# Split-precision projections in two passes, an odd mixer fed without its norm's factor, a final norm by blocks

### What does this kernel compute?

```python
def _rmsnorm(x, g):
    xf = x.astype(jnp.float32)
    y = xf * lax.rsqrt(jnp.mean(xf * xf, axis=-1, keepdims=True) + EPS)
    return (y * g.astype(jnp.float32)).astype(x.dtype)

def second_block(...):
    h = x
    for layer in range(DEPTH_2):
        hn = _rmsnorm(h, attn_norm[layer])
        if layer % 2 == 0:
            mix = _even_mixer(hn, ...)
        else:
            mix = _odd_mixer(hn, o_w_qkv[i], o_sinks[i], o_w_out[i], swa_slopes)
        h = h + mix
        h = h + _swiglu(_rmsnorm(h, ffn_norm[layer]), f_w_gate_up[layer], f_w_down[layer])
    return _rmsnorm(h, final_norm)

def _odd_mixer(h, w_qkv, sinks, w_out, swa_slopes):
    qkv = h @ w_qkv
    ...                      # 16 query heads, 2 key/value heads of 64, window 128
    return _swa_sink_attention(q, k, v, sinks, swa_slopes) @ w_out
```

### What does the change do?

Projections go through a chunk in passes. Where the input is long there, the first pass makes the two products with the high weights for all rows and pieces of the chunk, and the second the products with the low weights; TensorE waits for the low weights between the two. Where the input is only just made, there are three passes: high by high, low weights by high input, high weights by low input, and the low input is waited for in the third. Two fill products at the start are gone. The odd mixer transposes the tokens as they are; the factor goes onto the keys and queries (VectorE, by a row of factors) and onto the values (ScalarE, by a factor for each partition). The low split of the last chunk loaded ahead in a feed-forward moves from behind its last step to ahead of it. The final norm makes its factor block by block; the first block is written by VectorE, the second by ScalarE from tokens that VectorE has multiplied by the gain.

```diff
             def split_chunk(item, c, high, done, size=CHUNK_SIZE, behind=2):
                 split_pairs.append((item, c, high, done, size, behind))
-                pe.wait_ge(S("w_split"), len(split_pairs))
+                pe.wait_ge(S("w_high"), len(split_pairs))
+
+            def passes(ready):
+                orders = [[PARTS[0]], [PARTS[2]], [PARTS[1]]] if ready else [PARTS[0:2], [PARTS[2]]]
+                for n, parts in enumerate(orders):
+                    if n == 1:
+                        pe.wait_ge(S("w_split"), len(split_pairs))
+                    yield n, parts, n == len(orders) - 1
+
+            def await_input(ready, n, i):
+                if ready and n != 1:
+                    pe.wait_ge(*ready(i, "hi" if n == 0 else "lo"))

             def split_unit(name, item, pair, high, x, halves=(0, 1), bank=None, ready=None, behind=2):
...
-                for half in halves:
-                    for k in range(KD):
-                        if ready and half == 0 and k % 2 == 0:
-                            pe.wait_ge(*ready(k // 2))
-                        for n, (wp, xp) in enumerate(PARTS):
-                            last = mm(...)
+                for n, parts, end in passes(ready):
+                    for half in halves:
+                        for k in range(KD):
+                            if half == 0 and k % 2 == 0:
+                                await_input(ready, n, k // 2)
+                            for wp, xp in parts:
+                                last = mm(...)
# tokens_half and value_unit: the same order, passes outside, blocks and k inside;
# tokens_half hands a bank over in the last pass
...
             def split_ready(no):
-                return lambda i: (S("h_split"), 4 * no + i + 1)
+                return lambda i, part: (S("h_high" if part == "hi" else "h_split"), 4 * no + i + 1)
...
             give(last, "ab_rows")
-            idle_products(2, 7)
             project_tokens("gm_v", [("gm_v", 0), ("gm_v", 1)])
...
             ffn("ffn0", 0)
-            spread("att1", tm(11))
+            for i in range(4):
+                turn_piece("att1", 1, i, None)
...
             split_unit("qS0", ("o_in", 0), 0, page_high[6], x)
+            pe.wait_ge(*V("norm_rstd", 6))
+            o = take("att1_rows")
+            for b in range(NB):
+                last = mm(o[:, b * P:(b + 1) * P], rstd[:, b:b + 1].broadcast_to([P, P]), ident, True, True)
+            give(last, "att1_rows")
...
# ScalarE
-            token_rstd(5, residual_ready(1))
+            ready = residual_ready(1)
+            token_squares(ready, (0, 1))
             spread_high("att1", page_part[8], "att1")
+            token_rstd(5, ready, (2, 3))
...                    # keys and queries are no longer evacuated here
+                act(page(11)[:, T + b * P:T + (b + 1) * P], v[:, b * P:(b + 1) * P], ACT.Identity, "vS" if b else None,
+                    scale=rstd[:, b:b + 1])
...
             ffn("ffn1", 1)
-            token_rstd(7, residual_ready(3))
+            use_tables("ln_exp")
+            ready = residual_ready(3)
+            for b in range(NB):
+                token_squares(ready, (0, 1, 2) if b == 0 else (3,))
+                st.settle()
+                act(rstd[:, b:b + 1], squares[:, 1, b:b + 1], ACT.Ln, scale=1.0 / D, bias=part_mean[:, b:b + 1])
+                st.settle()
+                act(rstd[:, b:b + 1], rstd[:, b:b + 1], ACT.Exp, "norm_rstd", scale=-0.5)
+            st.settle()
+            for half in range(2):
+                act_e.wait_ge(*V("final_gained", half + 1))
+                act(piece(tm(11), 2 * half + 1), piece(tm(9), 2 * half + 1), ACT.Copy, "final_second", scale=rstd[:, 1:2])
# VectorE, feed-forward
                 if next_pairs:
-                    split_low(next_pairs - 1)
+                    split_low(next_pairs)
                 one(21, LayerSteps(layer))
-                if next_pairs:
-                    split_low(next_pairs)
# VectorE, odd mixer
-            token_scale("att1", 5)
             spread_low("att1", page_part[8], page_part[9], "att1")
             split_low(MIXER_PAIRS + 16)
+            v = await_full(ve, "att1_rows")
+            do(ve.tensor_copy(odd_rstd_rows, v[:, 0:T]), "att1_rows")
+            settle()
+            v = await_full(ve, "kS")
+            do(ve.tensor_tensor(page(11)[:, 0:T], v[:, 0:T], odd_rstd_rows, ALU.mult), "kS")
+            def queries_out(n):
+                v = await_full(ve, f"qS{n}")
+                do(ve.scalar_tensor_tensor(two_heads(page(2)[:, n * 512:(n + 1) * 512]), two_heads(v), DIL_SCALE,
+                                           bc(odd_rstd_rows, 1, [P, 2, T]), ALU.mult, ALU.mult), f"qS{n}")
+                settle()
+                ve.sem_inc(S("qS_ready"), 1)
...
# VectorE, end
-            for n in range(4):
-                g = page(10)[:, n // NB * HALF:(n // NB + 1) * HALF]
-                do(ve.scalar_tensor_tensor(piece(tm(11), n), piece(tm(0), n), rstd[:, n % NB:n % NB + 1], g, ALU.mult, ALU.mult),
-                   "final_tokens")
+            for half in range(2):
+                do(ve.scalar_tensor_tensor(piece(tm(11), 2 * half), piece(tm(0), 2 * half), rstd[:, 0:1], gain(half), ALU.mult, ALU.mult),
+                   "final_first")
```

More of the change, by code:

```diff
@@ L57 @@
 NEG = -1e30
-NORMS = ("ln_in", "ln1", "ln2", "att0", "att1", "final")
+NORMS = ("ln_in", "ln1", "ln2", "att0", "final")
 SECTIONS = {"mla": HEADS, "dil": HEADS, "swa": SWA_HEADS}
@@ L297, in build @@
         rstd_rows = page(2)[:, 3 * T:4 * T]
+        odd_rstd_rows = page(11)[:, 2 * T:3 * T]
         hidden = page(12)[:, 2 * T:5 * T].rearrange("p (r t) -> p r t", t=T)
@@ L446, in split_unit @@
                 w = {"hi": high.rearrange("p (k c) -> p k c", c=256), "lo": chunk_of(slot_low[slot_no(item_no[item])], pair)}
-                for half in halves:
-                    for k in range(KD):
-                        if ready and half == 0 and k % 2 == 0:
-                            pe.wait_ge(*ready(k // 2))
-                        for n, (wp, xp) in enumerate(PARTS):
-                            last = mm(o[:, half * T:(half + 1) * T], w[wp][:, k, half * P:(half + 1) * P],
-                                      x[xp][:, k, :], k == 0 and n == 0, k == KD - 1 and n == 2)
+                for n, parts, end in passes(ready):
[4 more added lines that the diff above has]
+                            for wp, xp in parts:
+                                last = mm(o[:, half * T:(half + 1) * T], w[wp][:, k, half * P:(half + 1) * P], x[xp][:, k, :],
+                                          half + k + n == 0 and xp == "hi", end and k == KD - 1)
                 if 1 in halves:
@@ L478, in tokens_half @@
                      "lo": chunk_of(slot_low[slot_no(item_no[item])], c, width, size)}
[L479 to L489, removed]
+                for n, parts, end in passes(ready if i == 0 else None):
+                    for b in blocks:
+                        o = take(names[b], banks[b]) if c == 0 and n == 0 else bank_of(names[b])
+                        for k4 in range(KD // 2):
+                            k = c * KD // 2 + k4
+                            if b == 0 and k % 2 == 0:
+                                await_input(ready if i == 0 else None, n, k // 2)
+                            for wp, xp in parts:
+                                last = mm(o[:, 0:width], x[xp][:, k, b * P:(b + 1) * P], w[wp][:, k4, :],
+                                          k + n == 0 and xp == "hi", end and k == KD - 1)
+                        if c and end:
+                            give(last, names[b])
                 if 1 in blocks:
@@ L508, in value_unit @@
                 w = {"hi": high.rearrange("p (k c) -> p k c", c=256), "lo": chunk_of(slot_low[slot_no(item_no[item])], c)}
[L509 to L513, removed]
+                for n, parts, end in passes(None):
+                    for b in blocks:
+                        for k in range(KD):
+                            for wp, xp in parts:
+                                last = mm(o[:, b * T:(b + 1) * T], x[xp][:, k, b * P:(b + 1) * P], w[wp][:, k, :],
+                                          b + k + n == 0 and xp == "hi", end and k == KD - 1)
                 if 1 in blocks:
@@ L545, in spread_done, with ready @@
             def spread_done(nm):
-                def ready(i):
+                def ready(i, part="lo"):
                     b, n = place[f"{nm}_T{i}"]
@@ L1164, in late_fill @@
                     tokens_half("o_out", 0, ("o_out", 0), 0, page_high[3], y, split_ready(4), blocks=(i - 8,), banks=(2, 3), behind=3)
-            pe.wait_ge(*V("kvS_ready", 1))
-            attend(heads, late_fill, {2 * n: ("qS_ready", n + 1) for n in range(4)}, {0: ("kvS_ready", 2)})
+            attend(heads, late_fill, {2 * n: ("qS_ready", n + 1) for n in range(4)}, {0: ("vS_ready", 1)})
```

(36 more changed lines are left out.)

### What did one profiled run look like?

The page is one execution under the profiler, slowest core; times in us unless marked ns, Lnnn a source line. Parts: engine busy times, 40 slices in busy tenths (PEclk is TensorE's granted clock), DMA queues, the critical chain, the costliest instruction groups (busy, mean ns, idle before and its releaser), DMA issues.

```text
span 1467.6 us, 25889 instructions
## 1 busy us (share of the span) xinstructions
PE 1396.2 (95%) x11102; PEld 1142.9 (78%) x11102; DVE 703.1 (48%) x1084; ACT 544.7 (37%) x852; POOL 20.5 (1%) x15
## 2 busy tenths in 40 slices
PE   7999998999999999999999979989999988999997
PEld 5899997879766665665666548879999976899996
DVE  6675894546621111111111056866655658665564
ACT  3455764145211111111111144655433447643342
POOL 0000002200000000000000000000000000000000
PEclk9999998999999999999999989999999999999999
DMA  9434432015779999999999992235454621345420
GB/s 392 177 152 172 173 122 110 3 58 234 311 330 422 425 426 426 424 426 426 424 426 425 425 412 77 87 139 206 177 196 170 231 101 71 142 186 202 173 86 29
DMA packets 31473, 351.98 MB, mean 240 GB/s; under 512 B 3088, under 2 KB 3344, under 8 KB 4880
## 3 DMA queue, kind: packets, MB, share of 16 engines
q1 hardware_dynamic: 31232, 349.49, 59.1%
q10 hardware_dynamic: 144, 1.05, 0.2%
HBM read 349.48 MB, written 1.05 MB: 239 GB/s over the span
## 4 chain that ended last, share of the span: by engine, by line
PE 81%; DVE 9%; ACT 4%; DMA 3%; issue 2%; DVEq 0%; ACTq 0%
PE psum L433 79%; DMA ring<-in_w 3%; DVE slot_lo L1780 2%; ACT pages L1196 1%; PE psum L523 1%; ACT mix_hi L1220 1%; DVE pages L1960 1%; PE psum L821 1%; DVE pages L2392 0%; DVE tiny L1728 0%; DVE pages L2297 0%; DVE pages L2330 0%; ACT w_hi L1220 0%; ACT gu_hi L1547 0%; DVE pages L1811 0%
## 5 line engine op out<-in xcount | busy, mean ns | idle before, releaser
L433 PE MATMUL psum<-pages 64*64 64x64 f32 (+11 forms) x3280 | 315.3, 312 | 10.2 <-ACT pages L1196 3.5
L433 PEld LDWEIGHTS psum<-pages 128*64 128x64 f32 (+4 forms) x3280 | 225.1, 153 | 86.6 <-issue 46.3
L433 PE MATMUL psum<-ring,pages 128*64 128x256 f32 (+1 forms) x1556 | 210.2, 423 | 4.2 <-DMA ring<-in_w 4.2
L433 PE MATMUL psum<-x_hi,gu_hi 128*128 128x256 f32 x704 | 199.7, 284 | 0.1
L433 PE MATMUL psum<-x_lo,gu_hi 128*128 128x256 f32 x704 | 199.2, 283 | 0.0
L433 PE MATMUL psum<-x_hi,gu_lo 128*128 128x256 f32 x704 | 199.2, 283 | 0.0
L433 PEld LDWEIGHTS psum<-ring,pages 128*64 128x64 f32 x1556 | 111.1, 137 | 89.0 <-issue 40.5
L1780 DVE TENSOR_TENSOR slot_lo<-ring,mix_hi 128x2048 fp32r<-128x2048 f32 x44 | 101.7, 2314 | 78.9 <-ACT mix_hi L1220 78.8
L433 PEld LDWEIGHTS psum<-x_hi,gu_hi 128*128 128x128 f32 x704 | 134.9, 192 | 2.2 <-DVE x_lo L1767 0.5
L433 PEld LDWEIGHTS psum<-x_lo,gu_hi 128*128 128x128 f32 x704 | 134.9, 192 | 1.6
L433 PEld LDWEIGHTS psum<-x_hi,gu_lo 128*128 128x128 f32 x704 | 134.9, 192 | 0.0
(11 more groups left out here) (227 smaller groups left out, 2198.1 us busy)
## 6 DMA issues: line engine op xcount, KB each, us to landing
ring<-in_w SPq DMA_DIRECT2D x58, 2048.0 KB, 25.7
pages<-in_w SPq DMA_DIRECT2D x38, 2048.0 KB, 26.0
ring<-in_ffn SPq DMA_DIRECT2D x44, 1536.0 KB, 6.2
ring<-in_w_in SPq DMA_DIRECT2D x16, 2048.0 KB, 8.5
ring<-in_e_in SPq DMA_DIRECT2D x3, 2048.0 KB, 39.2
ring<-in_w_pa SPq DMA_DIRECT2D x2, 2048.0 KB, 7.8
ring<-in_w_pb SPq DMA_DIRECT2D x2, 2048.0 KB, 7.9
ring<-in_w_o SPq DMA_DIRECT2D x2, 2048.0 KB, 7.5
```

What stands on the lines that cost most here:

```text
L433: return pe.matmul(o, lhsT, rhs, start=start, stop=stop, skip_group_check=True)
```

### How fast was the old version?

| | |
|---|---|
| time, median of 3 (lowest, highest) | 1469.64 us (1467.89, 1470.36) |
| the profiled execution: time, span | 1469.37 us, 1467.6 us |
| granted TensorE clock, mean | 0.984 |
| TensorE matmul busy | 1396.2 us (95%) |
| TensorE weight load busy | 1142.9 us (78%) |
| VectorE busy | 703.1 us (48%) |
| ScalarE busy | 544.7 us (37%) |
| chain that ended last: TensorE, VectorE, ScalarE, DMA | 81%, 9%, 4%, 3% |

### Faster or slower?

Faster: a run takes 1.0% less time than it did.

The kernel after takes 1453.46 us (median of 4, 1453.04 to 1456.6) against 1470.0 us of the kernel before on the same chip (1467.89 to 1473.43). The medians are 16.5 us apart. The ratio worked out from all runs is 0.9895, with a 95% interval of 0.9883 to 0.9908, which is 15.4 us of 1470.0. The profiled execution has a span of 1451.7 us and a mean granted clock of 0.988.

What follows compares the result with a forecast made beforehand. TensorE was taken to bound the kernel where the change acts, so gains were limited to its split waits and adjacent path work: 2.3 + 6 + 4.5 + 1 + 1 + 0.7 = 15.5 us, less 3 us, giving 1457 us, range 1449 to 1464.

Steps and rivals of the forecast that it cites:

- The start, 2.3 us: First projection: TensorE can start when the high half is ready instead of waiting for VectorE's low half; 2.3 us gained.
- run while it waited anyway: Start of the kernel: the two fill products that go were run while TensorE waited anyway; no gain counted for them.
- The waits for low parts, "6 us of 9.5": TensorE's later waits for low inputs (5.5 us) and low weights (4.0 us): the new order should hide 6 us.
- The odd mixer, 4.5 and 1 us: Transposing the residual itself removes about 4.5 us of waiting for scaled tokens; 4.4 us at clock 0.66 give back about 1.
- The low split moved ahead of the last feed-forward step, 1 us: Taking the 2.20 us split from behind the last feed-forward step leaves about 1 us less before the residual.
- The end, 0.7 us: Final norm: four products of 0.75 us or less follow the factor; two blocks over two engines save about 0.7 us.
- The 3 us taken off: Deduction of 3 us for VectorE evacuating odd attention's keys and queries, and later hand-over of a token projection's block.
- the second reason: Token projections: a block is handed over later in its chunk; part of the 3 us deduction, with no size of its own.
- The rival: TensorE's earlier products only wait for VectorE's unchanged chains; later hand-over and VectorE work lengthen mixers about 5 us: 1475 us; slower 0.03.

### Why was the prediction right?

The forecast was 1457 us in a range of 1449 to 1464 us, and 1453.46 us was measured. Its direction and its main mechanism hold. That it came within 4 us is partly luck: the term for the waits was too small, while those for the odd mixer and for the end were too large.

The main cause is the order of the products. With that order alone the kernel took 1458.66 us against 1469.22 us; with every other part of the change but not that order it took 1466.95 us. TensorE starts on the high weights, and on the high part of a fresh input, while VectorE still makes the low part. TensorE's waits for low parts of weights and of fresh inputs were 9.5 us in the kernel before, and 1.4 us of waits for high parts are left.

The forecast began by saying that outside the experts TensorE idles only where a weight or an input has just been split into its two parts. That was wrong, though no term of its sum rests on it: the three waits that it counted (5.5, 4.0 and 5.4 us) are 14.9 us of TensorE's 71.4 us of idle time. Among the others in the kernel before are these (us in total, times, longest us), for the first tokens at the start and for the attentions' probabilities, at which the change does not aim:

```profile
PE psum L523 <- DVE pages L1801: 9.1, 1, 9.1
PE psum L523 <- DVE pages L2330: 6.2, 5, 2.6
```

- **The start, 2.3 us:** right, 2.4 us (20.00 to 17.60). But the step "run while it waited anyway", said of the two fill products, was only half of it. With the new order and the fill products left in, the first product started at 18.55, so their removal is worth 0.95 us of the start. With the old order and the fill products gone, the granted clock was 0.82 and then 0.70 behind the longer pause, and the work there came 1.6 us later than before. The 4.0 us of waits for low weights also hold 0.8 us of this start, so the sum counted those twice.
- **The waits for low parts, "6 us of 9.5":** too small. From the first product to the experts the kernel gained 7.9 us more (2.40 to 10.26 us ahead), and in the even mixer 3.8 us (10.05 to 13.87), 11.7 us together. The idle time alone was taken too low: 9.5 us of waits became 1.4 us. The term also left out the clock: when two fill products filled one wait of 2.13 us in the old kernel, so that only the standstill went, the clock in the next 3.5 us was 1.00 instead of 0.51 and the work behind came 1.4 us earlier. In the first mixer 5.4 us of waits and this 1.4 us are 6.8 of the 7.9 us; the rest was not traced. The prediction had such a term for the odd mixer and none here. The clock did not fall behind every wait (the last section has one of 2.20 us with 1.00 behind it). And the even mixer's 3.8 us are not all the change: its waits for low parts were only 1.9 us, and an execution of the same old code there was 2.4 us faster than the trace of before. Taking the passes from the fresh inputs cost 6.0 us, and taking them from the weights, with the fill products back, 9.8 us.
- **The odd mixer, 4.5 and 1 us:** the first scores came 18.73 us ahead where the residual was 14.78 us ahead, so 4.0 us were won of the 5.5 us forecast, and the clock stayed at 1.00 where it had been 0.66. This is the odd mixer's own part: with the old order of products and everything else changed, the stretch took 21.56 us, as in after, against 25.51 us before. Two more executions of the old odd mixer took 26.23 and 26.33 us there, so the gain is 4.0 to 4.8 us.
- **The low split moved ahead of the last feed-forward step, 1 us:** right; the lead grew from 13.7 us at the feed-forward's start to 14.8 us at the residual. From the even mixer's last weight split to that residual the three traces with the old place of the split took 199.7 to 199.9 us, the five with the new one 198.7 to 198.8 us.
- **The end, 0.7 us:** 0.3 us. From TensorE's last piece in the chain to the end of the span it is 11.2 us before and 10.9 us after. That the four products set the pace was right: before, each of the four stores was issued 0.02 us behind its product, 0.66 us apart, the last at 1465.06, 8.7 us behind that piece. After, the last product ended at 1447.96, but the last two stores were issued one behind another, at 1448.22 and 1448.7, 7.9 us behind the piece. So 0.8 us were won up to the last store. From there to the end it is 2.5 us before and 3.0 us after; a store landed 2.1 us behind its issue before, and up to 2.5 us after. The step that failed is that the stores were left out of the sum: once the products no longer set their pace, their own issue and landing did.
- **The 3 us taken off:** 1.6 us of it is shown. VectorE's evacuations made the odd attention 37.29 us instead of 35.70 us, and with ScalarE doing them, without the norm's factor, it took 35.60 us. Behind the attention 1.6 us more were lost in the profiled execution (17.14 to 15.59 us ahead), at a granted clock of 0.54 for 7.5 us where the kernel before had 1.00. But that is no cost of the change: another execution of the same old code lost 1.5 us there (220.47 us from the last scores to the last residual, against 218.97), with the clock at 0.72. The later hand-over of a block, the second reason, does not show in the odd mixer: with the old order and its early hand-over the attention took 37.24 us, as long as with the new one (37.29 us).

The rival, that TensorE's earlier products would only wait for VectorE's unchanged chains, did not happen on the whole: the lead of 10.26 us ahead of the experts was still 10.05 us at their end. The two parts do not add up to the whole (10.6 us with the new order alone and 2.3 us with everything else, against 16.5 us). The start can account for 2.6 us of the difference: the fill products delay the kernel with the new order by 0.95 us, and their removal harms the old order by 1.6 us, each read from one trace. The remaining 1 us is within what executions of one kernel differ by here.

### What carries over to other kernels?

When an operand is made in two steps, order the products so that all those that need the first step run ahead of any that need the second; it costs no product, and here 9.5 us of waits became 1.4 us. Price a wait of TensorE by its idle time and by the slower products that can follow it: a 2.13 us wait here cost 3.5 us, while another of 2.20 us cost its idle time alone. Before a stage of a trace is put down to a change, see how much that stage differs between executions of unchanged code; here it was 2.4 us in one. When work moves from one engine to another to shorten a path, look at who sets the pace of the stage that it moves into, because here 2.1 us of evacuations within the attention gave back 1.6 us of the 4 us won.

### What did the runs show of the hardware?

Behind one standstill of TensorE of 2.13 us the granted clock was 0.51 over 3.5 us, while 1.9 us of fill products in that gap kept it at 1.00. The Trainium skill, in "TensorE: Matmul & The Clock Gate", section "What's actually happening", says that the gate knows two levels only, half rate and full rate, set by how busy the engine has been. The traces agree with the levels: stretches that lie within one level show 0.50 (64 to 66 us of the kernel before) or 1.00, and products of 256 columns there start about 0.21 us or 0.12 us apart.

The length of the standstill did not decide it here. Ahead of a projection at the end of the first mixer TensorE waits 2.20 us for the low part of a fresh input. Behind that wait the clock stayed at 1.00 in the trace of the kernel before, and fell in that of the same kernel with the two fill products 300 us earlier (length, busy, granted clock, DMA; before, then with the fill):

```profile
371.20:375.00 3.80, 3.78 (x17) 3.15 (x18) 3.80 (x5) 1.74 (x1) 0.00 (x0) 1.00 1.00 427
368.30:372.10 3.80, 3.79 (x12) 2.98 (x13) 3.80 (x5) 1.73 (x1) 0.00 (x0) 0.68 0.97 405
```

The clock also falls in places where the kernel was not changed, and not in every execution. In the stretches (length, busy, granted clock, DMA) of after, at the odd attention's end and behind it, it stood at half and then recovered:

```profile
1222.00:1229.50 7.50, 6.51 (x28) 5.35 (x29) 5.23 (x14) 3.79 (x13) 0.00 (x0) 0.54 0.00 1
1230.00:1236.00 6.00, 6.00 (x46) 4.35 (x44) 0.85 (x2) 1.46 (x3) 0.00 (x0) 1.00 0.00 0
```

The kernel before kept 1.00 at that place (1240 to 1246 us), but with the two fill products at 60 us, which leave this code alone, it fell there, and so it did with the passes alone. In the even attention it was the other way round. The first and third row are the kernel before, the second and fourth the same with the fill:

```profile
1240.00:1246.00 6.00, 4.61 (x36) 3.50 (x32) 4.41 (x12) 3.31 (x12) 0.00 (x0) 1.00 0.00 1
1238.50:1244.50 6.00, 4.99 (x27) 4.17 (x24) 4.42 (x12) 3.52 (x12) 0.00 (x0) 0.72 0.00 1
955.00:965.00 10.00, 7.38 (x33) 5.76 (x32) 8.01 (x26) 5.01 (x8) 0.00 (x0) 0.66 0.83 316
954.00:964.00 10.00, 7.38 (x58) 5.96 (x58) 8.61 (x30) 5.70 (x9) 0.00 (x0) 1.00 0.82 315
```

What decides it was not found. The first pair goes with 1.5 us, the second with 2.4 us between two executions of the same code. Executions of one kernel lie up to 6 us apart here (1464.0 to 1470.25 us with everything but the passes); that the clock makes all of it is not shown.
